# One input transfer of 2 MB in place of two of 1 MB at the head of an encoder layer

**Profiler page.** The page is one execution under the profiler, slowest core; times in us unless marked ns, Lnnn a source line. Parts: engine busy times, 40 slices in busy tenths (PEclk is TensorE's granted clock), DMA queues, the critical chain, the costliest instruction groups (busy, mean ns, idle before and its releaser), DMA issues.

```text
span 768.2 us, 7065 instructions; the slowest of 8 cores (762.2 to 768.2 us)
## 1 busy us (share of the span) xinstructions
PE 532.2 (69%) x3067; PEld 242.3 (32%) x3067; DVE 187.7 (24%) x355; ACT 66.3 (9%) x110; POOL 106.4 (14%) x103
## 2 busy tenths in 40 slices
PE   1999987888997798777756566766655170077765
PEld 1557544455685442222100101101023070071000
DVE  5127000003120010000000001003857998720001
ACT  2234200000020020010000000001020000010000
POOL 0000300000000000000000000000051478845300
PEclk9968878777898998899555655656576555557555
DMA  8999999999999999999999999999999999999992
GB/s 257 341 340 338 340 341 340 337 346 344 340 340 334 344 335 342 343 336 340 344 330 344 343 338 341 337 334 343 340 340 328 343 339 343 340 337 328 346 338 88
DMA packets 35954, 254.27 MB, mean 331 GB/s; under 512 B 4584, under 2 KB 4712, under 8 KB 5098
## 3 DMA queue, kind: packets, MB, share of 16 engines
q1 hardware_dynamic: 26452, 189.68, 72.6%
q0 software_dynamic: 9472, 64.15, 24.6%
HBM read 257.92 MB, written 0.26 MB: 336 GB/s over the span
## 4 chain that ended last, share of the span: by engine, by line
DMA 55%; PE 28%; DVE 11%; issue 2%; ACT 2%; POOL 2%; DVEq 0%; POOLq 0%; ACTq 0%
PE psum L467 28%; DMA weight_ring<-w_in 21%; DMA x_normed<-peer_v,expert_index_once 7%; DMA weight_ring<-w_out 7%; DMA weight_ring<-peer_u,expert_index 6%; DMA weight_ring<-peer_wq 4%; DMA weight_ring<-w_proj_a 3%; DMA weight_ring<-w_ple_gate 3%; DMA weight_ring<-w_proj_b 3%; DVE weight_ring L1497 2%; POOL weight_ring L440 1%; DMA x_normed<-x_in 1%; DVE norm_stats L1112 1%; DVE h_features L1424 1%; DVE decays L1454 1%
## 5 line engine op out<-in xcount | busy, mean ns | idle before, releaser
L467 PE MATMUL psum<-h_features,weight_ring 128*128 128x160 f32 (+2 forms) x576 | 125.3, 398 | 18.3 <-DMA weight_ring<-w_in 18.2
L467 PEld LDWEIGHTS psum<-h_features,weight_ring 128*128 128x128 f32 (+1 forms) x576 | 105.1, 214 | 46.7 <-DMA weight_ring<-w_in 26.7
L467 PE MATMUL psum<-weight_ring,transposed_a 128*32 128x512 f32 x384 | 80.8, 936 | 45.8 <-DMA weight_ring<-w_ple_gate 20.6
L467 PE MATMUL psum<-weight_ring,h_features 128*32 128x512 f32 (+1 forms) x640 | 72.7, 580 | 6.3 <-DMA weight_ring<-w_in 6.3
L467 PE MATMUL psum<-decay_logs,decays 128*128 128x32 f32 (+2 forms) x160 | 30.5, 382 | 64.7 <-DVE decay_logs L1489 47.2
L1497 DVE SCALAR_TENSOR_TENSOR weight_ring<-weight_ring,x_normed 128x2048 f32<-128x2048 f32 x24 | 54.5, 2290 | 11.1 <-DMA weight_ring<-peer_u,expert_index 11.1
L467 PEld LDWEIGHTS psum<-decay_logs,decays 128*128 128x128 f32 (+1 forms) x160 | 30.0, 291 | 68.1 <-issue 49.0
L440 POOL DMA_INDIRECT x_normed<-peer_u,expert_index x4 | 6.7, 1683 | 321.4 <-DVE expert_index L1369 320.4
L467 PE MATMUL psum<-weight_ring,decay_logs 128*32 128x256 f32 (+1 forms) x192 | 46.6, 517 | 6.5 <-DMA weight_ring<-w_in 6.5
L440 POOL DMA_INDIRECT weight_ring<-peer_u,expert_index x24 | 41.0, 1706 | 33.2 <-DVE weight_ring L1497 26.2
L467 PE MATMUL psum<-weight_ring,expert_weight_sel 128*32 128x512 f32 x168 | 35.2, 950 | 14.8 <-DMA weight_ring<-peer_v,expert_index_once 13.7
(11 more groups left out here) (253 smaller groups left out, 384.0 us busy)
## 6 DMA issues: line engine op xcount, KB each, us to landing
weight_ring<-w_in SPq DMA_DIRECT2D x104, 1024.0 KB, 22.7
weight_ring<-w_proj_b SPq DMA_DIRECT2D x16, 1024.0 KB, 24.8
weight_ring<-w_out SPq DMA_DIRECT2D x16, 1024.0 KB, 25.9
weight_ring<-peer_wq SPq DMA_DIRECT2D x16, 1024.0 KB, 26.2
weight_ring<-w_ple_gate SPq DMA_DIRECT2D x16, 1024.0 KB, 26.0
weight_ring<-w_proj_a SPq DMA_DIRECT2D x8, 1024.0 KB, 26.8
x_normed<-x_in SPq DMA_DIRECT2D x2, 1024.0 KB, 8.3
weight_ring<-w_ple SPq DMA_DIRECT2D x2, 1024.0 KB, 38.2
```

The source lines that it names most:

```text
L467: return pe.matmul(dst, lhs, rhs, start=start, stop=stop, skip_group_check=True)
```

**Starting point.**

| what | before |
|---|---|
| measured time | 768.88 us |
| span of the profiled execution | 768.2 us, cores 762.2 to 768.2 us |
| bytes moved, mean rate | 254.27 MB, 331 GB/s |
| DMA share in 40 slices | 8 in the first, 9 in the next 38, 2 in the last |
| busy: PE, DVE, ACT, POOL | 532.2, 187.7, 66.3, 106.4 us |
| chain that ended last | DMA 55%, PE 28%, DVE 11% |
| x transfers on that chain | 1% |

**Computes.**

```python
h = layer_norm(x, ln_emb_g, ln_emb_b)              # x: 256 tokens x 2048, float32
z = h @ w_in[i] + b_in[i]                          # 2048 x IN_WIDTH
# neighbourhood attention and gated linear attention on the slices of z ...
h = layer_norm(DEEPNORM_ALPHA * h + merged @ w_out[i], ln_a_g[i], ln_a_b[i])
ple = (p[i] @ w_ple[i]) * jax.nn.sigmoid(h @ w_ple_gate[i])
y_c = peer(h, peer_wq[i], peer_sub_keys[i], peer_u[i], peer_v[i])   # 128 experts of each token
h = layer_norm(DEEPNORM_ALPHA * h + y_c + ple, ln_b_g[i], ln_b_b[i])
```

**Modification.** Block 0 and block 1 of a partition now lie one behind the other in the source, which the host arranges before launch. One transfer of 128 rows of 16 KB brings both, with one semaphore, and both statistics loops wait for that one semaphore. Nothing else differs.

```diff
-        x_landed = [sem(f"x_landed_{n}") for n in range(BLOCKS)]
+        x_landed = sem("x_landed")
...
-            for tt in range(BLOCKS):
-                sp.dma_start(xn[:, tt * D:(tt + 1) * D], x_in[tt]).then_inc(x_landed[tt], 16)
+            sp.dma_start(xn[:], x_in).then_inc(x_landed, 16)
             sp.dma_start(const[:], consts).then_inc(consts_landed, 16)
...
             for tt in range(BLOCKS):
                 for q in range(4):
                     if q == 0:
-                        dve.wait_ge(x_landed[tt], 16)
+                        dve.wait_ge(x_landed, 16)
...
-            "x_in": x[order].reshape(BLOCKS, P, D),
+            "x_in": x[order].reshape(BLOCKS, P, D).transpose(1, 0, 2).reshape(P, BLOCKS * D),
```

**Predicted.** The prediction took the kernel to be bound by its DMA engines nearly everywhere. Its terms were zero on the DMA plus 0.1 us for uneven queues, giving 769.0 us, with a range of 767.8 to 771.0 us.

**Effect.** Change in run time: +0.26%.

The change makes the kernel slower by 0.26%: 771.86 us (median of 22 runs) against 769.81 us for the kernel before in the same comparison, a ratio of 1.0026 with a 95% interval of 1.0017 to 1.0034. That is 2.0 us. The profiled execution of the kernel after took 769.7 us on its slowest core (762.9 to 769.7 us over the cores).

What follows compares the result with a forecast made beforehand.

Steps and rivals of the forecast that it cites:

- The lag: At the head, first statistics wait until about 10.9 us; the serial chain to the first ring release moves by 3.2 us.
- the bytes: In the x load, one transfer is taken away but no byte; the sum on the DMA is zero.
- the queue doesn't run dry, with 0.9 us to spare: At the ring's first refill, queued data lasts until 31.3 us; refill data moves from 30.4 us, so nothing is lost.
- the time from an issue to its first bytes: At the ring's first refill, issued at 29.1 us: an estimated 1.3 us until its data moves.
- uneven queues: On the DMA engines, an allowance of 0.1 us, the only time added to the forecast.
- The rival: Queues run empty twice before the ring is full; 3.2 us reaches the end, 772.1 us; slower by over 0.2%: chance 0.26.
- TensorE makes up its lag later: After the ring's first refill, TensorE recovers its 3.2 us late start, so that it costs no time.

**Why the prediction was wrong.**

It forecast no change, 769.0 us in a range of 767.8 to 771.0 us, with a chance of 0.66 for a time within 0.2%; the kernel took 771.86 us, 0.26% above the kernel before. Of the miss of 2.9 us, 0.9 us is that the kernel before itself took 769.81 us in this comparison and not 768.88 us, and 2.0 us is the change, where the forecast had put 0.1 us.

**The main cause.** VectorE, and with it TensorE, starts 3 us later, so the slots of the weight ring are released later, and the DMA engines run out of queued work. On the slowest cores their share from 36 to 40 us is 0.98 before and 0.73 after. In the mean of the cores 18.88 MB are moved in the first 60 us before and 17.89 MB after. The kernel is bound by its DMA nearly to the end, so bytes that are not moved then are moved at its end: 0.87 MB are missing at 100 us and 0.86 MB at 200 us. What shows it: on one core of the kernel after the DMA engines moved nothing from 38 to 39 us, when all of the 11.15 MB issued until then had been moved; with two transfers of 1 MB kept and VectorE made to wait for both, the ratio was 1.0056 (1.0035 to 1.0078), with no large transfer in it; and a useless transfer of 1 MB queued at that place, which costs 0.53% in the kernel before, adds nothing measurable to that late kernel (1.0039, 1.0025 to 1.0052, for both together). In the four kernels with a late start and no such transfer (the change, the wait for both, and the change with two other orders of the ring's first entries), the MB missing at 100 us (0.70, 0.87, 1.12, 1.30) and the ratios (1.0022, 1.0026, 1.0032, 1.0056) rise in the same order. Added to the change the useless transfer gave 1.0049 (1.0032 to 1.0066), less than the sum of the two costs, though that pair alone hardly decides. It is not a slower TensorE: from the first statistics to the third refill of the ring a core took 27.0 us in the mean, both before and after.

**The lag was right.** The prediction said that the first statistics would move from 7.68 to about 10.9 us and the lag of 3.2 us would reach the first refill of the ring. On the slowest core the statistics started at 10.89 us. In the mean of the 8 cores they went from 7.1 to 10.2 us, and the first refill from 25.5 to 28.7 us.

**The layout and the bytes were right.** No byte is saved, and rows of 16 KB in the source with two transfers gave 0.9994 (0.9985 to 1.0004). The Trainium skill, "DMA: Bandwidth & Descriptors", section "Rules for kernel authors", asks for 128 partitions and at least 1 MiB in a DMA for the best bandwidth. Both forms meet that, and the trace agrees that there was nothing to win: 8.79 MB by 30 us before, 8.84 MB after.

**The step that failed: "the queue doesn't run dry, with 0.9 us to spare".** This step compared the first refill, issued at 29.1 us and moving its data from 30.4 us, with the end of the 9.05 MB issued before it, at 31.3 us. It failed twice. First, the moment that was looked at had no margin: the slowest core's DMA share from 28 to 32 us was 0.79, the mean of all cores 0.91. Two terms were mis-sized. For the time from an issue to its first bytes the prediction took 1.3 us; at the third refill, where the queue was empty and it can be read, it was 1.1 us and 1.6 us on two cores of the kernel after, and 0.9, 2.2 and 2.3 us on three cores with two transfers and the wait for both. And for uneven queues it allowed 0.1 us, but on the slowest core the share was down to 0.62 from 30 to 32 us, though 0.39 MB of the 9.05 MB were left at 30 us: the engines did not run empty together. Second, and this is most of the loss, only the first refill was looked at. The two slots released there bring what is issued to 9.05 + 2.10 = 11.15 MB. The next slot is released only after TensorE's low-rank stage, whose result ScalarE begins to copy, and whose slot SyncE refills, at 34.1 us before and at 37.2 us after in the mean of the cores. 8.84 MB are gone by 30 us, and the other 2.31 MB last 6.8 us at 340 GB/s, to 36.8 us. Before, the release at 34.1 us came ahead of that by 2.7 us; after, it came behind it. Two cores of the kernel after had moved 11.16 and 11.26 MB by 40 us, where the limit is 11.15 MB (the 11.26 MB hold the first bytes of the third refill), and their DMA shares from 38 to 40 us were 0.20 and 0.29. They are cores 1 and 4, on which TensorE ran equal matmuls more slowly than on others (last section); their third refill came at 39.8 and 38.3 us.

**The rival was the outcome, its size was not.** The prediction's way to the slower side was that the queues run empty twice before the ring is full again, at 772.1 us, a loss of 3.2 us. They did run empty twice, and the loss was 2.0 us. The lag is 3.1 us and the margin before the second gap was some 1.4 us (2.7 us less the 1.3 us that a transfer takes to its first bytes, an estimate), which would leave 1.7 us. That this is near the measured 2.0 us is in part luck, as the lag of single cores spread widely and the first gap is not in the sum.

**"TensorE makes up its lag later" was true and no help.** On the slowest core TensorE first waits for a tile of weights at 67.10 us before and at 71.61 us after. From the chain of the kernel before, and then that of the kernel after (start us, us, what):

```profile
24.13 9.46 PE psum L467 x100
...
42.62 24.47 PE psum L467 x146
67.10 17.49 DMA weight_ring<-w_in
```

```profile
10.89 2.48 DVE norm_stats L1111 x4
...
26.84 11.15 PE psum L466 x100
...
39.02 32.57 PE psum L466 x210
...
71.61 16.41 DMA weight_ring<-w_in
```

Until then the only reserve is the nine slots. A different order of the first nine entries, with two more tiles ahead of the low-rank stage, took the gap at 36 to 40 us away (mean share 1.00), but one at 56 to 60 us came in its place (0.44 on the slowest core), and the ratio was 1.0022 (1.0010 to 1.0033). With one more tile of 1 MB among the first nine it was 1.0032 (1.0015 to 1.0048). Neither took the loss away, since both leave the lag as it is.

**What stays open.** Of the 0.99 MB that are missing at 60 us, about 0.68 MB belong to the windows with low shares (28 to 32 and 36 to 44 us, mean rates before less after, times 4 us). The other 0.31 MB are lost from 44 to 56 us, where the mean share is 0.97 to 1.01 but the rate 301 to 312 GB/s against 328 to 340 before. Why busy engines move less there was not looked into. Nor was it found out why the engines did not run empty together near 30 us. That the one transfer costs less than the wait for both (1.0026 against 1.0056) fits its start, 0.6 us earlier, its third refill, 1.2 us earlier, and 31.58 against 31.15 MB moved by 100 us, but it was not taken further; the two intervals lie side by side (1.0034 and 1.0035).

**What to carry to other kernels.**

In a kernel that its DMA binds from the first microsecond to the last, the compute engines at the head still matter through one thing, the release of the buffers that let the next transfers be issued. Before merging two transfers, follow the earliest consumer of the first half to the releases, and compare what is issued with what is moved at every release up to the moment at which the ring is safely full, and above all behind a long stage that holds a slot, not at the first one alone. A merged transfer also makes its first consumer wait for all of it: here the wait for 2 MB ended 3.1 us later than that for the first 1 MB had, and with the same bytes the kernel took 2.0 us longer. The Trainium skill, "DMA: Bandwidth & Descriptors", section "Rules for kernel authors", says to issue a transfer early, compute, and wait for it late; no run here moves an issue, so none shows that rule.

**What the hardware showed that was not expected.**

Equal matmuls ran at two speeds while the records gave the same granted clock. On the slowest core before (core 2), the first 32 matmuls of 128x256 on the weights took 1.93 us (60 ns each):

```profile
24.74 1.93 PE L467 MATMUL psum<-weight_ring,h_features 128*32 128x256 f32 x32
```

On core 4 after they took 3.64 us (114 ns each), and the low-rank stage behind them began as slowly:

```profile
26.90 3.64 PE L466 MATMUL psum<-weight_ring,h_features 128*32 128x256 f32 x32
30.31 7.75 PE L466 MATMUL psum<-h_features,weight_ring 128*16 128x256 f32 x62
```

The window from 28 to 30 us on that core (granted clock, DMA share and GB/s are the last three):

```profile
28.00:30.00 2.00, 2.00 (x24) 0.90 (x18) 0.00 (x0) 0.00 (x0) 0.00 (x0) 1.00 0.95 309
```

The granted clock in that window is 1.00, which is 2.4 GHz, and on this core it reads 1.00 from 24 to 40 us. The time per matmul is that of the lower level, 1.2 GHz: later on core 2 before, 32 matmuls of the same shape took the same 3.64 us where the records do give 0.50.

```profile
49.41 3.64 PE L467 MATMUL psum<-weight_ring,h_features 128*32 128x256 f32 x32
```

```profile
50.00:52.00 2.00, 2.00 (x28) 0.85 (x24) 1.81 (x1) 0.16 (x1) 0.00 (x0) 0.50 1.03 344
```

What TensorE did ahead of the matmuls near 25 us was alike on the two cores: the transposes of block 1 (3.67 us), an idle time of 1.36 and 1.37 us, and two small matmuls, which took 0.68 us on core 2 before and already 1.19 us on core 4 after. The same 3.64 us with a granted clock of 1.00 stand on core 1 of the kernel after and on core 0 of the kernel that waits for both blocks. Slow matmuls at this place do not come from the late start: in the kernel before they took 3.45 and 3.47 us on cores 3 and 5, and there the records show 0.50. Up to the third refill it costs such a core about 2.6 us (1.7 us here, and 0.9 us in the stage behind, 7.75 us for its first 62 matmuls against 6.86 us), so the lag in the ring differs from core to core. From the first statistics to the third refill it was 25.9 us on four cores of the kernel after and 29.0 us on cores 1 and 4. The slowest cores compared above differ in this too: the third refill came at 33.6 us on core 2 before and at 38.0 us on core 5 after, where the same 32 matmuls took 3.53 us, so 4.4 us lie between them and 3.1 us between the means. The Trainium skill, "TensorE: Matmul & The Clock Gate", section "Seeing it yourself", says that on trn2 the clock's trace events have been seen to be unreliable and should not be trusted one by one; the rows here agree.
